# Rest rows of an expert block as four quarter strips, both halves of its result rows in one ScalarE operation, and another order of the last stage

## What was changed

The rest rows of an even block are now made by products of 256 columns each, which put quarter q of the columns into partitions 32q to 32q+31 of one bank and accumulate over the two halves of the hidden width there; ScalarE moves them with one operation, and GpSimd adds them to the sum as 128 pieces of 1 KB instead of 32 rows of 4 KB. ScalarE moves both halves of the 128 main rows in one operation of 1,024 columns over two banks, and VectorE moves no result rows any more. One of the four shared products that stood behind the last block goes between the last two down products, and the identity product of tile 0 and the waits are put among the others. The loads of the last stage come as sum 0's tiles 0 to 3, sum 1's tile 0, and then tiles of the two sums in turn.

```diff
@@ experts_pool
-            pool.wait_ge(y_act, t + 2)
+            pool.wait_ge(y_ready, t + 2)
             pool.sem_inc(pool_pass, 1)
-            pool.wait_ge(y_dve, YS[1] + before(YS, i, j + 1))
-            pool.sem_inc(pool_pass, 1)
-            for half, r in enumerate((P, REST[b])[0:STORES[b]]):
+            pool.indirect_dma_start(
+                out=routed_rows[b],
+                out_offset=bass.IndirectOffsetOnAxis(ap=to_row[b][:, 0:1], axis=0),
+                in_=ysb[b][:, 0, :], in_offset=None,
+                bounds_check=SEQ - 1, oob_is_err=False, compute_op=ALU.add
+                ).then_inc(y_stored[b], 16)
+            if REST[b]:
+                pool.wait_ge(y_rest_ready, 2 * RESTS[0] + before(RESTS, i, j))
+                pool.sem_inc(pool_pass, 1)
                 pool.indirect_dma_start(
-                    out=routed_rows[b],
-                    out_offset=bass.IndirectOffsetOnAxis(ap=to_row[b][0:r, half:half + 1],
-                                                         axis=0),
-                    in_=ysb[b][0:r, half, :], in_offset=None,
-                    bounds_check=SEQ - 1, oob_is_err=False, compute_op=ALU.add
+                    out=routed_quarters,
+                    out_offset=bass.IndirectOffsetOnAxis(ap=to_row[b][:, 1:2], axis=0),
+                    in_=ysb[b][:, 1, 0:QD], in_offset=None,
+                    bounds_check=NQ * SEQ - 1, oob_is_err=False, compute_op=ALU.add
                     ).then_inc(y_stored[b], 16)
@@ experts_pe
                 for c in range(2):
-                    if first:
-                        pe.wait_ge((y_act, y_dve)[c],
-                                   (t + 1, YS[1] - YS[(j - 1) % 2] + before(YS, i, j) + 1)[c])
+                    if first and c == 0:
+                        pe.wait_ge(y_ready, t + 1)
...
             if REST[b]:
-                pe.wait_ge(y_dve, YS[1] + before(YS, i, j))
-            for c in range(2 if REST[b] else 0):
-                for k in range(FT):
-                    at = rest_at(c, k)
-                    mm = pe.matmul(bank[at:at + REST[b], 6 + c, :], hid_rest[:, k, :],
-                                   wd_raw[b][:, k, c * 512:(c + 1) * 512],
-                                   start=True, stop=True)
-                mm.then_inc(down_done, 1)
+                pe.wait_ge(y_rest_ready, RESTS[0] + before(RESTS, i, j))
+            for k in range(FT if REST[b] else 0):
+                for q in range(NQ):
+                    mm = pe.matmul(bank[q * SQ:(q + 1) * SQ, 6, 0:QD], hid_rest[:, k, :],
+                                   wd_raw[b][:, k, q * QD:(q + 1) * QD],
+                                   start=(k == 0), stop=(k == FT - 1))
+                    if k == FT - 1 and q % 2:
+                        mm.then_inc(down_done, 1)
...
             down(i, j)
+            if more == 1:
+                pe.wait_ge(sdn_loaded, 16)
+                pe.wait_ge(hid_ready, (i + j) * FT + 2 * FT + 1)
+                pe.sem_inc(pe_pass, 1)
+                shared_down(pe, 0)
             if not more:
-                pe.wait_ge(sdn_loaded, 16)
-                for n in range(BY_BANK):
-                    if n == BY_BANK // 2:
-                        pe.wait_ge(y_act, i + j + 2)
-                        pe.sem_inc(pe_pass, 1)
-                        pe.wait_ge(y_dve, YS[1] + before(YS, i, j + 1))
-                        pe.sem_inc(pe_pass, 1)
-                    shared_down(pe, n)
+                shared_down(pe, 1)
+                pe.wait_ge(y_ready, i + j + 2)
+                pe.sem_inc(pe_pass, 1)
+                shared_down(pe, 2)
+                add_first_sum(pe, 0)
+                pe.wait_ge(y_rest_ready, RESTS[0] + before(RESTS, i, j))
+                pe.sem_inc(pe_pass, 1)
+                shared_down(pe, 3)
@@ experts_act
-            act.wait_ge(down_done, done + 1)
-            act.activation(ysb[b][:, 0, 0:512], bank[:, 4, :], ACT.Copy,
-                           scale=of_row[b][:, 0, 1:2]).then_inc(y_act, 1)
-            for c in range(2 if REST[b] else 0):
-                act.wait_ge(down_done, done + 3 + c)
-                at, to = rest_at(c, 1), rest_at(c, 0)
-                act.activation(y_rest[to:to + REST[b], :], bank[at:at + REST[b], 6 + c, :],
-                               ACT.Copy, scale=of_row[b][at:at + REST[b], 1, 1:2]
-                               ).then_inc(y_rest_ready, 1)
+            act.wait_ge(down_done, done + 2)
+            act.activation(halves(ysb[b][:, 0, :]), bank[:, 4:6, :], ACT.Copy,
+                           scale=of_row[b][:, 0, 1:2]).then_inc(y_ready, 1)
+            if REST[b]:
+                act.wait_ge(down_done, done + 4)
+                act.activation(ysb[b][:, 1, 0:QD], bank[:, 6, 0:QD], ACT.Copy,
+                               scale=of_row[b][:, 1, 1:2]).then_inc(y_rest_ready, 2)
@@ experts_dve
-            dve.tensor_copy(to_row[b][:, :], of_row[b][:, :, 0]).then_inc(of_ready, 1)
+            if REST[b]:
+                dve.tensor_scalar(to_row[b][:, 1:2], of_row[b][:, 1, 0:1], float(NQ),
+                                  quarter[:, 0:1], ALU.mult, ALU.add)
+            dve.tensor_copy(to_row[b][:, 0:1], of_row[b][:, 0, 0:1]).then_inc(of_ready, 1)
...
+        split_lo(0, 0)
         dve.wait_ge(lists_rest_loaded, 16 * NQ)
         dve.wait_ge(sched_loaded, 16)
-        split_lo(0, 0)
...
             rows_of(i, j)
-            dve.wait_ge(down_done, DOWNS[1] + before(DOWNS, i, j) + 2)
-            dve.tensor_scalar(ysb[b][:, 0, 512:D], bank[:, 5, :], of_row[b][:, 0, 1:2],
-                              None, ALU.mult).then_inc(y_dve, 1)
-            for c in range(2 if REST[b] else 0):
-                dve.wait_ge(y_rest_ready, before([2 * (r > 0) for r in REST], i, j) + c + 1)
-                at = rest_at(c, 0)
-                dve.scalar_tensor_tensor(
-                    ysb[b][0:REST[b], 1, c * 512:(c + 1) * 512],
-                    bank[at:at + REST[b], 6 + c, :],
-                    of_row[b][at:at + REST[b], 1, 1:2], y_rest[at:at + REST[b], :],
-                    ALU.mult, ALU.add).then_inc(y_dve, 1)
@@ last_sp
-        for b in range(2):
-            sp.wait_ge(stores_done, b + 1)
-            for j in range(TILES):
-                sp.dma_start(routed[b][:, j, :], routed_rows[b][cols(j), :]
-                             ).then_inc(routed_ready[b][j], 16)
+        def load_sum(b, j):
+            sp.dma_start(routed[b][:, j, :], routed_rows[b][cols(j), :]
+                         ).then_inc(routed_ready[b][j], 16)
+
+        sp.wait_ge(stores_done, 1)
+        for j in range(BY_BANK):
+            load_sum(0, j)
+        sp.wait_ge(stores_done, 2)
+        load_sum(1, 0)
+        for j in range(BY_BANK, TILES):
+            load_sum(1, j - BY_BANK + 1)
+            load_sum(0, j)
+        for j in range(TILES - BY_BANK + 1, TILES):
+            load_sum(1, j)
@@ last_pe
-        for n in range(BY_BANK):
+        for n in range(1, BY_BANK):
             add_first_sum(pe, n)
```

More of the change, by code:

```diff
@@ L78 @@
 DOWNS = tuple(4 if r else 2 for r in REST)
-YS = tuple(3 if r else 1 for r in REST)
+RESTS = tuple(2 if r else 0 for r in REST)
 STORES = tuple(2 if r else 1 for r in REST)
@@ L133, in build @@
     routed_rows = [nc.dram_tensor(f"routed_rows{b}", (SEQ, D), F32).ap() for b in range(2)]
+    routed_quarters = routed_rows[0].rearrange("t (q f) -> (t q) f", q=NQ)
     sched_dram = nc.dram_tensor("sched_dram", (P, 4), I32).ap()
@@ L227, in build @@
     sg = m.at("sg", 40960, [P, FT, SEQ], F32)
-    y_rest = m.at("y_rest", 49152, [P, 512], F32)
     sh = m.at("sh", 57504, [P, FT, SEQ], F32)
@@ L643, in build @@
     silu_ready, hid_ready, hid_step = sem("silu_ready"), sem("hid_ready"), sem("hid_step")
-    y_act, y_dve = sem("y_act"), sem("y_dve")
+    y_ready = sem("y_ready")
     halves = lambda a: a.rearrange("p (c t) -> p c t", c=2)
-    def rest_at(c, k):
-        return (2 * c + k) * SQ
     def before(counts, i, j):
@@ L1326, in experts_dve @@
         for done_sem, count in ((up_done, UPS), (down_done, DOWNS[1]),
-                                (y_act, 1), (y_dve, YS[1]), (hid_ready, FT)):
+                                (y_ready, 1), (hid_ready, FT),
+                                (y_rest_ready, RESTS[0])):
             dve.sem_inc(done_sem, count)
```

## The computation

```python
N_EXPERTS = 64; TOP_K = 8; D_EXPERT = 256; D_SHARED = 256

def _swiglu(x, w_gu, w_down):
    f = w_down.shape[0]
    gu = x @ w_gu
    return (jax.nn.silu(gu[..., :f]) * gu[..., f:]) @ w_down

    # _routed_experts, for every block of rows of one expert
    def body(b, acc):
        ...
        gu = x_pad[rows] @ w_gu[e]
        y = ((jax.nn.silu(gu[:, :f]) * gu[:, f:]) @ w_down[e]) * rw[:, None]
        return acc.at[rows].add(y)

    # the layer
    h = _layer_norm(ALPHA * h + mix, ln_gain[i, 0], ln_bias[i, 0])
    ffn = routed + shared
    h = _layer_norm(ALPHA * h + ffn, ln_gain[i, 1], ln_bias[i, 1])
```

## Baseline

| what | value |
|---|---|
| median of 3 runs | 1239.85 us (1237.76 to 1241.42) |
| the profiled execution, its own time | 1239.79 us |
| its span in the trace | 1237.9 us |
| TensorE matmul, busy | 1183.2 us (96%) |
| VectorE, busy | 776.8 us (63%) |
| ScalarE, busy | 425.1 us (34%) |
| GpSimd, busy | 613.7 us (50%) |
| HBM read and written | 278.61 MB and 55.20 MB |

### One profiled run, no edit

One profiled execution on the slowest core, in us unless ns is written; L12 is line 12 of the kernel. 1 busy time (PEld: TensorE's weight loads), 2 busy tenths in 40 slices (PEclk: granted clock), 3 DMA queues, 4 the chain that ended last, 5 costly groups with the idle time before them and its releaser, 6 DMA issues.

```text
span 1237.9 us, 22316 instructions
## 1 busy us (share of the span) xinstructions
PE 1183.2 (96%) x7154; PEld 1000.6 (81%) x7154; DVE 776.8 (63%) x1628; ACT 425.1 (34%) x582; POOL 613.7 (50%) x507
## 2 busy tenths in 40 slices
PE   6999999999999899999999999999999999999995
PEld 6897989847874499898889889888888888898842
DVE  6665657478998256566566566566566566656628
ACT  5253535263342032333333333233233233233313
POOL 5323222000656456566656656656656666666210
PEclk9999999999999999999999999999999999999998
DMA  9211111313353799999999999999999999999783
GB/s 357 74 35 52 34 51 35 143 64 143 103 171 106 285 320 353 362 374 358 364 369 358 364 369 356 361 367 351 359 365 350 359 347 349 364 343 354 223 280 157
DMA packets 85925, 325.96 MB, mean 263 GB/s; under 512 B 16149, under 2 KB 32610, under 8 KB 61058
## 3 DMA queue, kind: packets, MB, share of 16 engines
q1 hardware_dynamic: 57888, 253.70, 52.2%
q0 software_dynamic: 27696, 71.42, 23.1%
q10 hardware_dynamic: 306, 0.37, 0.1%
HBM read 278.61 MB, written 55.20 MB: 270 GB/s over the span
## 4 chain that ended last, share of the span: by engine, by line
PE 57%; DMA 18%; DVE 12%; issue 5%; ACT 4%; DVEq 1%; POOL 1%; SPq 1%; ACTq 0%; POOLq 0%
PE bank L981 26%; DMA wd_raw<-in_w_down 14%; PE bank L118 9%; PE bank L120 9%; PE bank L119 9%; PE bank L450 2%; PE bank L1008 2%; POOL expert_list L812 1%; DVE wd_lo L1380 1%; ACT wd_hi L1110 1%; DVEq L708 1%; DMA win_raw<-in_w_in 1%; DMA routed<-routed_rows 1%; DVE routed L1486 1%; DVE h L1169 1%
## 5 line engine op out<-in xcount | busy, mean ns | idle before, releaser
L981 PEld LDWEIGHTS bank<-xT,wgu 128*128 128x128 f32 x4096 | 512.2, 191 | 49.8 <-issue 29.3
L981 PE MATMUL bank<-xT,wgu 128*128 128x160 f32 (+1 forms) x4096 | 524.5, 289 | 12.4 <-DVE hid_lo L1372 9.0
L833 POOL DMA_INDIRECT xg<-h_rows,from_row x288 | 331.6, 1151 | 108.4 <-issue 83.6
L1380 DVE TENSOR_TENSOR wd_lo<-wd_raw,wd_hi 128x1024 fp32r<-128x1024 f32 x128 | 151.3, 1223 | 239.9 <-ACT wd_hi L1110 235.8
L1110 ACT ACTIVATE wd_hi<-wd_raw 128x1024 fp32r<-128x1024 f32 x128 | 128.3, 1049 | 344.0 <-DMA wd_raw<-in_w_down 344.0
L863 POOL DMA_INDIRECT routed_rows<-ysb,to_row x96 | 147.1, 1533 | 189.5 <-DVE ysb L1421 147.3
L812 POOL DMA_INDIRECT expert_list<-entry,place x64 | 64.7, 1010 | 127.6 <-DVE place L1230 110.0
L118 PE MATMUL bank<-hT_hi,win_hi 128*128 128x348 f32 (+1 forms) x320 | 113.6, 355 | 9.6 <-DVE hT_lo L548 9.6
L358 POOL TENSOR_TENSOR win_lo<-win_raw,win_hi 128x1024 fp32r<-128x1024 f32 x16 | 44.6, 2793 | 142.7 <-ACT win_hi L473 142.7
L119 PE MATMUL bank<-hT_lo,win_hi 128*128 128x348 f32 (+1 forms) x320 | 113.1, 353 | 0.0
L120 PE MATMUL bank<-hT_hi,win_lo 128*128 128x348 f32 (+1 forms) x320 | 112.8, 353 | 0.0
(11 more groups left out here) (219 smaller groups left out, 1471.1 us busy)
## 6 DMA issues: line engine op xcount, KB each, us to landing
wgu<-in_w_gu SPq DMA_DIRECT2D x128, 1024.0 KB, 18.9
wd_raw<-in_w_down SPq DMA_DIRECT2D x64, 1024.0 KB, 13.3
win_raw<-in_w_in SPq DMA_DIRECT2D x16, 512.0 KB, 3.8
routed<-routed_rows SPq DMA_DIRECT2D x16, 512.0 KB, 11.0
xg<-h_rows,from_row POOLq DMA_INDIRECT x288, 9.3
hT_raw<-in_hT SPq DMA_DIRECT2D x8, 520.0 KB, 7.8
routed_rows<-zeros POOLq DMA_DIRECT2D x1, 4096.0 KB, 17.1
wout_raw<-in_w_out SPq DMA_DIRECT2D x1, 4096.0 KB, 13.9
```

The costliest lines, as they stand in the source:

```text
L833: pool.indirect_dma_start(out=xg[b][:, g, :], out_offset=None, in_=h1_quarters, in_offset=bass.IndirectOffsetOnAxis(ap=from_row[b][:, g:g ...
L981: mm = pe.matmul(bank[:, 2 * f + half, 0:BLOCK[b]], wgu[j % WGU][:, f, k, c:c + P], xT[b][:, k, 0:BLOCK[b]], start=(k == 0), stop=(k == KT ...
L1380: dve.tensor_tensor(wd_lo[b][:, k, :], wd_raw[b][:, k, :], wd_hi[b][:, k, :].bitcast(F32), ALU.subtract).then_inc(wd_lo_ready, 1)
```

## Timing with the edit

The edit saved 0.58% of the run time.

| | before | changed |
|---|---|---|
| median | 1239.85 us (7 runs) | 1233.03 us (7 runs) |
| profiled execution, span | 1237.9 us | 1230.9 us |
| TensorE matmul, busy | 1183.2 us | 1176.6 us |
| VectorE, busy | 776.8 us | 689.5 us |
| ScalarE, busy | 425.1 us | 417.2 us |

The ratio is 0.9942, with a 95% interval of 0.9926 to 0.9958. The changed kernel is faster by 0.58%, about 7 us; 1228 us had been forecast, with a range of 1213 to 1235.

The account below looks back on a forecast made before the run. The prediction took the DMA to set the loop's pairs and a chain through the last stores, sum loads and VectorE's additions to set the end: 1239.9 - 2 (loop) - 10 (last stage), about 1228 us, range 1213 to 1235.

Parts of the forecast that it names:

- The loop: Pairs of blocks: full DMA sets them; VectorE's 9.0 us wait goes, the down product waits instead; gain 2 us.
- a few tenths: Loop, before some down products: ScalarE's longer operation is hidden except for a few tenths of a us.
- a DMA share of 1.02: Loop: DMA engines at a share of 1.02 to 1.03 in early and later pairs, carrying 371 and 358 GB/s.
- The last stage: After the loop: first addition waits for the fifth load, not the ninth, and starts near 1192 instead of 1201.87; 10 us less.
- one load behind it: Last stage: one load follows the last stores' landing near 1187, putting the first addition near 1192.
- the landing of the last store: Last stage: last stores land near 1187, ahead of one load and the first addition.
- the stores of sum 0: Last stage: sum 0's stores are issued about 2 us sooner.
- the gain reaches the end whole: Last stage, first addition to end: the 10 us gained at the first addition is carried to the end whole.
- The 1 KB pieces of the rest rows' store: Loop, strongest way to end slower: they slow a full DMA by 0.5 us per pair, 16 us in 32 pairs; 1246 us.
- the DMA has room: Loop, the faster alternative: pairs return to 22.55 us, 26 pairs give 20 us; kernel at 1210 us.

## Afterwards

### Why the kernel became faster, by less than forecast

**What the change is worth.** The kernel took 1233.03 us instead of 1239.85 us, a ratio of 0.9942 (0.9926 to 0.9958). The main cause is that VectorE's first addition in the last stage waits for the fifth load of the two sums instead of the ninth. With the new order of the loads alone the kernel before became 0.32% faster (0.9968, 0.9953 to 0.9982), and its first addition came 17.1 us after the end of the last down product instead of 21.1 us. All of the change but the order of the loads made it 0.26% faster (0.9974, 0.9962 to 0.9985), with the first addition after 19.3 us. In that part two things are seen: some 1.5 us less in the loop, and ScalarE moving the result rows without VectorE, so that the last store of sum 0 is issued at 1177.04 instead of 1181.34 and the loads begin at 1182.03 instead of 1186.06 (1.4 us of both because the last down product ends sooner). The first addition starts at 1194.91 instead of 1201.87, and everything behind it takes 36.0 us as before.

**The loop: right, and the size nearly so.** The prediction held that the DMA sets the pairs of blocks, that VectorE's shorter steps would only let the weights land later against TensorE until the down product waits, and that 2 us would come of it in all. Pairs stayed at 23.3 us. The up product's wait for VectorE, 9.0 us in 26 pairs, disappeared, and a wait of the down product for ScalarE's longer move took its place, 14.2 us in 21 waits of up to 0.9 us; the prediction had a few tenths there before some down products. Two runs show why. With the result rows moved ahead of the weights' split, 1.8 us shorter behind the landing, the weights landed 15.3 us after their issue instead of 13.1 us and the kernel gained nothing (0.9930 against 0.9942, overlapping intervals). With 12% fewer bytes in the loop the same instructions of the compute engines took 22.56 us per pair, and the kernel 1212 us. What the change gave here is read from the long stretch between two up products, one near 453 us and one near 1105 us: 652.9, 654.1 and 653.2 us in three profiles with the loop of before, 651.7, 652.8 and 651.3 us in three with the changed one. The means differ by 1.5 us, where 2 us were forecast; single profiles spread by as much.

The prediction leaned on a DMA share of 1.02 for this, and that evidence was weaker than it looked: the kernel with fewer bytes shows 1.01 at 320 GB/s, with TensorE busy throughout. What carried the argument was the other row, ScalarE's wait for the down weights of 308.7 us in the loop of the kernel before, which stayed at 313.2 us with the change and was 65.9 us with fewer bytes. The Trainium skill, in "Perfetto Trace Analysis", section "Identifying the Most-Contended Engine", warns that occupancy is misleading for the sixteen DMA engines and sends the reader to HBM utilization. These traces agree: the DMA engines moved 366 GB/s in a pair that the DMA holds up, and 320 GB/s in one that it doesn't, at nearly the same share.

**The last stage: the chain right, the size wrong.** The prediction had the first addition wait for the last store and one load behind it. It put the landing of that store near 1187 and the addition near 1192, and counted 10 us, besides the 2 us of the loop. The chain was that one; the last stage gave 5.5 us. The step that failed is the landing of the last store. It was forecast 6.2 us after the end of the last down product of the kernel before (1180.79), and in the changed kernel it came 11.7 us after it (1191.04 against 1179.37). Two things had been left out.

First, the store to sum 1 of the last block isn't issued sooner: it is issued 2.2 us after the last down product's end before and after the change, and only the stores of sum 0 are, by 2.9 us where about 2 us were forecast. In the kernel before it landed 8.6 us after that end, so 2.4 us of the forecast were never there.

Second, the loads now run into it. Since sum 0's stores are out sooner, the four loads of sum 0, 2 MB, are issued from 0.5 us after this store on, and it took 9.5 us instead of 6.4 us. With one load ahead instead of four it took 6.6 us. Three other kernels with four or more loads 0.5 us behind that store showed 9.2 to 9.3 us, one of them with the old order of the loads; three in which the first load was issued 2.9 to 3.1 us behind it showed 6.1 to 6.4 us, two of them with the new order. So 3 us went to contention that the sooner stores of sum 0 bring, and not the order of the loads. The first addition came 3.9 us behind the landing and not 5 us, which gave 1.1 us back.

The forecast that the gain reaches the end whole was right, 36.0 us from the first addition to the end in both, but it holds only as long as the later tiles arrive in time: in the run with one load ahead the first addition came 10.2 us after the store's issue instead of 13.4 us, and TensorE, at 5.15 us per tile against VectorE's 3.9, then had the late tiles to catch up with, so that nothing was left of it. With the last stage alone changed, where tile 0 came 3.1 us too late for TensorE, it took 37.4 us.

In the Trainium skill, "DMA: Bandwidth & Descriptors", section "Queues, rings and completion order", each DMA engine takes turns between the queues that have work for it, a packet at a time. By that rule a store on GpSimd's queue shares the engines with SyncE's loads, though it was issued first. The 9.5 us beside four loads and the 6.6 us beside one agree with it; the packets of the two queues were not followed one by one, so where the two meet is not shown.

**The ways it could have gone otherwise.** The 1 KB pieces of the rest rows' store, feared at 0.5 us per pair, cost nothing that shows: the loop didn't get longer, at 366 GB/s in the pair read and some 3,000 packets more in all. No run had them alone, so a small cost could hide in the loop's gain. That the DMA has room, which would have given 1210 us, is excluded: pairs stayed at 23.3 us, and with 12% fewer bytes they fell to 22.56 us and the kernel to 1212 us.

**What stays open.** That the order of the loads and the rest of the change simply add up (0.32% and 0.26% against 0.58%) is within what the intervals allow, not shown beyond them. The last stage alone, load order and TensorE's order together, gave 0.37% (0.9963, 0.9948 to 0.9979), not distinguishable from the load order's 0.32%; what TensorE's order is worth by itself was not resolved. The clock of the last down product may be part of it, and that differed between profiles: with the old order of TensorE it ran at 0.50 for the most part in the kernel before and at 1.00 in the one with the order of the loads alone.

### What to carry to other kernels

Where prefetched loads land later and later until an engine waits, the DMA sets the pace, and taking work off the engines only moves the wait: look at the time from issue to landing, which grew here by about what was freed, and count the bytes. At the end of a kernel, count how many transfers stand ahead of the first step of the last chain, and order them so that this step has what it needs first. Look up the row of the very transfer that the step then waits for, and not of one beside it. Then price what is issued close behind its last dependency as contention for that dependency, and check that the tiles behind the first one still arrive in time.

### What the runs showed of the hardware

- The share of the DMA engines reads 1.01 at 320 GB/s and 1.03 at 417 GB/s (the loads of the sums in the kernel before, 1191 to 1202 us). So a share of 1 does not tell that no more would fit.
- A store that adds 128 rows of 4 KB to HBM landed 6.6 us after its issue with one load of 0.5 MB issued 0.5 us behind it, 9.2 to 9.5 us with four or more from 0.5 us behind it on, and 6.1 to 6.4 us where the first load came 3 us behind it.
- Eight matmul passes of 512 columns in four strips of 32 columns of TensorE (the rest rows' product) took 1.07 us before, and sixteen passes of 256 columns took 1.07 us after; twice as many instructions cost nothing here.
- ScalarE's move of 1,024 columns over two banks took 1,115 ns, and 512 columns took 687 ns before, so the 512 columns more, in a second bank, cost 428 ns in one operation.
- After 2.6 us of idleness TensorE's last down product ran at a granted clock of 0.50; with a shared product in the gap the clock stayed at 1.00, and so it did in the kernel with the order of the loads alone, which was idle there for 1.5 us.
